# Value pages of a paged attention kernel: both 512-column halves of a page in one 32-lane group of TensorE, in two PSUM banks, instead of in two lane groups of one bank

## The reference, cut to what the change touches

The kernel computes one layer of a decoder for a prompt of 512 tokens and for eight sequences that each add one token and hold 4096 cached positions in 32 pages of 128 rows. The change lies in the attention of the eight sequences over their cached values.

## Time and profile before

| | |
|---|---|
| time, median of 3 runs | 2894.68 us (2891.38 to 2902.18) |
| the profiled execution | 2891.38 us, span 2889.0 us |
| PE busy | 2657.7 us (92%) |
| DVE busy | 1433.9 us (50%) |
| ACT busy | 717.9 us (25%) |
| mean granted TensorE clock | 0.943 of full speed |

### The profile page before, as it was taken

One profiled execution on the slowest core, in us unless ns is written; L12 is line 12 of the kernel. 1 busy time (PEld: TensorE's weight loads), 2 busy tenths in 40 slices (PEclk: granted clock), 3 DMA queues, 4 the chain that ended last, 5 costly groups with the idle time before them and its releaser, 6 DMA issues.

```text
span 2889.0 us, 51192 instructions
## 1 busy us (share of the span) xinstructions
PE 2657.7 (92%) x20040; PEld 2348.7 (81%) x20040; DVE 1433.9 (50%) x5622; ACT 717.9 (25%) x954; POOL 18.2 (1%) x57
## 2 busy tenths in 40 slices
PE   6999999966767876998999999999999999999998
PEld 4999777742223322998999999999999999999998
DVE  6347666669756664335443434344343434343433
ACT  4322111112222333223212222222222222222221
POOL 0000000000000000000000000000000000000000
PEclk8999999986766779999999999999999999999999
DMA  5468999999999986431332222223322222332221
GB/s 208 131 214 286 358 342 374 337 356 339 361 371 342 364 323 227 152 118 59 99 105 90 88 88 88 88 94 104 96 88 88 88 88 88 101 104 89 88 88 63
DMA packets 265893, 518.28 MB, mean 179 GB/s; under 512 B 14178, under 2 KB 171451, under 8 KB 265108
## 3 DMA queue, kind: packets, MB, share of 16 engines
q1 hardware_dynamic: 243373, 483.17, 47.3%
q10 hardware_dynamic: 20247, 25.73, 2.5%
q0 software_dynamic: 2032, 6.13, 0.6%
HBM read 491.35 MB, written 24.05 MB: 178 GB/s over the span
## 4 chain that ended last, share of the span: by engine, by line
PE 79%; DMA 10%; DVE 5%; SPq 3%; issue 2%; ACT 1%; ACTq 0%; DVEq 0%
PE ps L617 77%; DMA t_r<-in_cache_v 8%; DVE t_work L1511 3%; SPq L520 2%; DMA t_r<-in_cache_k 1%; SPq L518 1%; PE ps L620 1%; DVE t_wl L1381 1%; ACT t_wh L1028 0%; DMA t_work<-in_x_prompt 0%; DVE t_work L1381 0%; DMA t_auxW<-in_pool_w 0%; DVE t_auxW L1381 0%; DVE t_auxH L1385 0%; DMA scr_proj<-t_stg 0%
## 5 line engine op out<-in xcount | busy, mean ns | idle before, releaser
L617 PE MATMUL ps<-t_xh,t_wh 128*128 128x260 f32 x4608 | 941.8, 284 | 6.9 <-DVE t_xl L1381 5.2
L617 PE MATMUL ps<-t_xh,t_wl 128*128 128x260 f32 x4608 | 935.0, 283 | 0.0
L617 PE MATMUL ps<-t_xl,t_wh 128*128 128x260 f32 x4608 | 933.8, 283 | 0.0
L1381 DVE TENSOR_TENSOR t_wl<-t_wraw,t_wh 128x1024 fp32r<-128x1024 f32 x376 | 460.0, 1225 | 905.1 <-ACT t_wh L1028 905.0
L1028 ACT ACTIVATE t_wh<-t_wraw 128x1024 fp32r<-128x1024 f32 x376 | 398.3, 1060 | 1564.9 <-PE ps L617 1564.7
L617 PEld LDWEIGHTS ps<-t_xh,t_wh 128*128 128x128 f32 x4608 | 714.1, 189 | 45.1 <-issue 36.8
L617 PEld LDWEIGHTS ps<-t_xh,t_wl 128*128 128x128 f32 x4608 | 714.2, 189 | 0.0
L617 PEld LDWEIGHTS ps<-t_xl,t_wh 128*128 128x128 f32 x4608 | 713.0, 189 | 0.0
L1511 DVE CUSTOM_DVE_ANT_0 t_work<-t_r,t_work 128x128 f32<-128x128 f32 x2048 | 455.2, 287 | 113.4 <-DMA t_r<-in_cache_k 101.5
L617 PE MATMUL ps<-t_r,t_pr 128*8 128x512 f32 x1024 | 234.1, 700 | 151.6 <-DMA t_r<-in_cache_v 144.8
L617 PE MATMUL ps<-t_hh,t_wh 128*128 128x260 f32 x1408 | 283.6, 283 | 3.4 <-issue 3.4
(11 more groups left out here) (213 smaller groups left out, 1060.9 us busy)
## 6 DMA issues: line engine op xcount, KB each, us to landing
t_r<-in_cache_k SPq DMA_DIRECT2D x256, 512.0 KB, 7.4
t_r<-in_cache_v SPq DMA_DIRECT2D x256, 512.0 KB, 6.6
t_wraw<-in_w_up SPq DMA_DIRECT2D x44, 2048.0 KB, 8.0
t_wraw<-in_w_down SPq DMA_DIRECT2D x22, 2048.0 KB, 7.9
t_wraw<-in_w_in SPq DMA_DIRECT2D x20, 2048.0 KB, 9.5
t_wraw<-in_w_o SPq DMA_DIRECT2D x8, 2048.0 KB, 12.0
scr_proj<-t_stg ACTq DMA_DIRECT2D x40, 256.0 KB, 4.6
t_aux<-scr_proj ACTq DMA_DIRECT2D x8, 768.0 KB, 12.6
```

The lines of the kernel that those rows point to most:

```text
L617: return pe.matmul(out, lhsT, rhs, start=start, stop=stop)
L1381: return dve.tensor_tensor(out, in0, in1, op)
```

```diff
-        osb = work[:, 7168:7680]
+        osb = work[:, 7168:8192]
...
                 pe.wait_ge(v_loaded[p % RING], r * (16 * PAGES // RING) + 16 * (p // RING + 1))
+                lane = 32 * (p % 4)
                 for c in range(2):
-                    lane = 32 * (2 * (p % 2) + c)
-                    last = mm(ps[lane:lane + HEADS, 4, :], pr[:, p, :], vring[:, p % RING, c * 512:(c + 1) * 512],
-                              p < 2, p >= PAGES - 2)
+                    last = mm(ps[lane:lane + HEADS, 4 + c, :], pr[:, p, :], vring[:, p % RING, c * 512:(c + 1) * 512],
+                              p < 4, p >= PAGES - 4)
                 last.then_inc(v_used, 1)
...
-                        last = mm(ps[:, 7, 144 + h:145 + h], osb[:, (h % 4) * P:(h % 4 + 1) * P], quad[:, h:h + 1])
+                        last = mm(ps[:, 7, 144 + h:145 + h], osb[:, h * P:(h + 1) * P], quad[:, h:h + 1])
...
-                    copy(osb, ps[:, 4, :]).then_inc(o_rows, 1)
+                    copy(osb.rearrange("p (c n) -> p c n", c=2), ps[:, 4:6, :]).then_inc(o_rows, 1)
...
-            lanes = ident[:, :].rearrange("p (a b m) -> p b m a", a=2, b=2)
-            for c in range(2):
-                dve.tensor_reduce(quad[:, 4 * c:4 * c + 4], lanes[:, c, 4 * c:4 * c + 4, :], AX.X, ALU.add)
-            dve.memset(ps[:, 4, :], 0.0).then_inc(o_zero, 1)
+            dve.tensor_reduce(quad[:, :], ident[:, :].rearrange("p (j m) -> p m j", j=4)[:, 0:HEADS, :], AX.X, ALU.add)
+            dve.memset(ps[:, 4:6, :], 0.0).then_inc(o_zero, 1)
```

## The result

The changed kernel takes 2910.57 us (median of 16 runs, 2903.87 to 2918.95) against 2893.82 us before: a ratio of 1.0069, 95% interval 1.0056 to 1.0084, so 16 to 24 us slower. The profiled execution took 2908.62 us, with a span of 2906.8 us. One of the 16 runs of the kernel before took 9639.97 us; without it their median is 2893.69 us.

A forecast was written before the change was run, and what follows sets the result against it. TensorE nearly bounds the chunk slots, DMA leads from slot 80. Chunk slots +57 us, slots 80 to 149 +13, tail +7 and copy +2 make +79 us, 2974 us; 8 times in 10 between 2920 and 3035.

The forecast's parts named there:

- step 1: Slots 39 to 79: a pair of pages takes some 2.6 us instead of 0.86, 1.7 us more in each of 41 slots.
- step 3: Slots 80 to 149: longer pages mostly fill TensorE's waits for DMA but return ring slots later, +13 us.
- Step 2: Slots 39 to 79: TensorE's idle time, 0.3 us in each slot, is taken off the added time, leaving about +57 us.
- Step 4: Tail, 32 pages: each held 0.86 us longer in a ring of four costs a quarter of that, +7 us.
- Step 5: Copy of two banks: under 0.6 us more, eight times, partly exposed, +2 us.
- The case that the prediction named for a time near 2900 us: Everywhere: next page's group starts at once, a pair takes 1.7 us, slots stay at DMA's pace; within 0.5% given 0.05.

## Why the prediction missed, step by step

**Main cause.** A page's two halves, put into one lane group of TensorE, run one after another and no longer side by side. With the two banks and the long copy kept but the halves in different groups, the kernel took 2894.68 us (ratio 1.0003, interval 0.9981 to 1.0025); with them in one group, 2910.57 us (1.0069, 1.0056 to 1.0084). Most of it arises in slots 39 to 79, where TensorE also multiplies a chunk of the input projection in each slot and is the bound: with halves shared there alone the time rose by 15.6 us (ratio 1.0054). The direction was right; the size, 79 us forecast and about 20 measured, was not, and 2910.57 us lie below the range of 2920 to 3035. Two terms of the sum failed: the cost of a pair of pages (step 1, some 35 us too much) and the stretch from slot 80 on (step 3, some 18 us too much, 11 to 24 by the interval). The rest of the 59 us are about 4 us of idle time and 2 us for a copy.

**Step 1, the cost of a pair: mis-sized by a factor of two.** The prediction said that halves in one group take 1.7 us a page, which holds, and that the next page starts 0.86 us later because its weight loads are held back, so that a pair would take 2.6 us instead of 0.86 (without the fill). The trace after shows pairs at 1.90 us with the fill, 1.73 without: 0.86 us more than before, not 1.7. The loads come in the order four, two, two at 404.94, 405.38 and 405.81 us, and the load that waits for the second page's data starts 13 ns after that of the first page. So two pages in different lane groups run side by side from the start. The prediction had reasoned from the matmuls for the forget gate, which stand in one lane group and whose loads stretched over 0.54 us. They held nothing on what a later matmul of another group does meanwhile; the step went beyond them. The pair of the kernel before held it: its eight records, two for each group, took 1.04 us. Four of them had started by 403.10 us, and the other four started from 403.18 us on, 0.43 us after the first, so each group's second record waited for its first:

```profile
402.75 0.62 PE L617 MATMUL ps<-t_r,t_pr 128*8 128x512 f32 x4
```

Such a waiting record didn't hold back the groups behind it in the program, even before the change. This step takes 41 x 0.86 = 35 us out of the sum. On this the Trainium skill, "TensorE: Matmul & The Clock Gate", Part 3, says that weight loads overlap running matmuls "only when row_grp differs", and that matmuls are "strict FIFO, no reordering". This trace differs from both. All these loads use all 128 rows and differ only in the lane group of their output, and the second page's first load ran beside the first page's first matmul; and the second page's first matmul starts at 404.96 us, the first page's last at 406.23 us.

**Step 2, idle time that absorbs it: about right, a little low.** Subtracted were 0.3 us in each of 41 slots, 12 us. Between 300 and 610 us TensorE's idle time before value pages fell from 16.2 to 0.6 us. So of 35 us about 16 vanish, and 20 are left: the chunk stage grew from 308.5 to 329.1 us, and with halves shared in these slots alone to 328.3.

**Step 3, the stretch from slot 80 on: the forecast cost did not come.** Forecast were 13 us more, for ring slots given back later, without a working. With halves shared in these slots alone the ratio was 0.9984 (0.9961 to 1.0007): some 5 us less, and by the interval no more than 2 us more. In the profiled executions of before and after the stage became 13.6 us shorter, but it took anything from 474.9 to 491.2 us in kernels that keep the halves apart in it. So the forecast loss is excluded, and a gain is likely but not shown. The prediction took the clock as given, though the profile of before showed 0.65 there. Before, TensorE waited for pages in these slots (busy 260 of 350 us) and stood at 1.2 GHz, half of 2.4, for 273 of 484 us; after, the longer page matmuls kept it busy for 283 of 350 us, and half clock fell to 93 us. At half clock the same eight records of a pair take 1.90 us, at full clock 1.04, both seen before the change:

```profile
1052.97 1.90 PE L617 MATMUL ps<-t_r,t_pr 128*8 128x512 f32 x8
...
1076.00 1.04 PE L617 MATMUL ps<-t_r,t_pr 128*8 128x512 f32 x8
```

Four useless matmuls in each of these slots of the kernel before made it faster: 2884.35 us, ratio 0.9966 (0.9941 to 0.9992), with 137 us of half clock. That speaks for the clock as what pays here, without isolating it. The Trainium skill, in the same page, Part 1, says that the clock gate follows how busy TensorE has been recently; these traces agree: the granted clock from 700 to 1050 us was 0.71 with TensorE busy for 260 us, and 0.92 with 283.

How a higher clock shortens a stretch in which DMA was busy 0.95 stays open. The heads' matmuls between the pages are faster (two of 512 columns took 1.12 us at full clock and 2.07 at half), and ring slots could come back sooner for it. But from 700 to 1050 us DMA moved 365 to 375 GB/s in the three kernels with the higher clock there and 350 to 370 GB/s in the four others, which overlap. Nor does the time follow the clock alone. Over 35 runs of the kernel before it fell by about 20 us for each 0.01 of mean granted clock (2914.63 us at 0.934, 2876.03 at 0.949), while halves shared from slot 80 to 148 raised the clock from 0.941 to 0.969 for some 5 us. Runs in which pages come late would be long and at a low clock both; that was not tested.

**Step 4, the tail: right.** Forecast were 7 us for the last sequence's 32 pages, which hold one of four ring slots 0.86 us longer each. The tail went from 52.9 to 61.8 us, and with halves shared in the tail alone to 60.4 us, at 258 GB/s in place of 294, while kernels with halves apart needed 52.8 to 54.4 us. The total time with halves shared in the tail alone, ratio 1.0016 (0.9993 to 1.0039), agrees but doesn't prove it. 0.4 us of the 8.9 are the longer copy at the end.

**Step 5, the copy: nothing to measure.** Forecast were 2 us for copying two banks eight times. With two banks and the long copy but the halves in different groups the ratio was 1.0003 (0.9981 to 1.0025), in which 2 us would not show.

With halves shared in slots 39 to 79 alone, from slot 80 to 148 alone and in the tail alone, the times changed by 15.6, -4.6 and +4.6 us. They add up to 15.6 us against 20 us for the whole, within their intervals.

**The case that the prediction named for a time near 2900 us** was that the next page's group starts at once and that DMA then covers the added matmul time everywhere. Its first half came true; its second didn't, since 16 us of idle time can't cover 35.

## What to carry to other kernels

Small float32 matmuls in different lane groups of TensorE overlap (eight records in 1.04 us here); in one group they don't, even in two banks (1.90 us). But later ones of another group may fill in, so count what stands in the queue over several instructions and not within one. Before pricing more TensorE work in a stretch where it waits, read its granted clock: below full speed, the clock may pay back part of the work or all of it. Don't read a gain out of one pair of profiles before you know how much the stage differs between executions of one kernel. Price added work stage by stage, against the idle time of the engine in that stage.

## What the runs showed of the hardware that was not expected

- Matmuls of different lane groups start out of program order. With two pages ready, the second page's first matmul record started 13 ns after the first page's, and 1.28 us ahead of the first page's last one. The program has all four records of the first page ahead of those of the second.
- Adding useless matmuls, about 1.0 us at full clock, to each of 69 slots in which TensorE was busy 74% of the time took about 10 us off the kernel (ratio 0.9966, 0.9941 to 0.9992): half clock there fell from 273 to 137 us in the profiled executions.
- Over 35 runs of the kernel before, a mean granted clock higher by 0.01 went with some 20 us less; halves shared from slot 80 to 148 raised the clock by 0.028 and took off some 5 us. The one can't be read as the price of the other.
